# Last prompt head: VectorE sums half of the width instead of a quarter, with a final pass and a store of y by halves

### What does this kernel compute?

```python
ug = u_tab[eidx]
act = jax.nn.gelu(jnp.einsum('td,thkd->thk', xb, ug, preferred_element_type=jnp.float32))
vg = v_tab[eidx]
out = jnp.einsum('thk,thkd->td', gate * act, vg.astype(jnp.float32))
...
y = _layer_norm(DEEPNORM_ALPHA * h + f, ln2_g, ln2_b)
```

### What was edited?

In the last head (the last 16 `v` rows) TensorE multiplies two blocks of 512 columns for each row, and VectorE sums the other 1024 columns; in the head before it the split stays at three blocks and 512 columns. The two heads are written out one after the other in TensorE's stream. Two identity matmuls add VectorE's sum to banks 2 and 3. For the second tile the statistics of banks 0 and 1 no longer wait for these. The last pass of the norm and the store of y go by halves of the width, for both prompt tiles.

```diff
-        quarter = at(lo_sx, 512)
+        rest = at(lo_sx, HALF)
...
             for a in range(PT):
-                sp.wait_ge(y_ready, a + 1)
-                sp.dma_start(O["y"][a * P:(a + 1) * P, :], yt).then_inc(y_out, 16)
-            sp.wait_ge(y_out, (2 + PT) * 16)
+                for c in range(2):
+                    sp.wait_ge(y_ready, 2 * a + c + 1)
+                    sp.dma_start(O["y"][a * P:(a + 1) * P, c * HALF:(c + 1) * HALF],
+                                 yt[:, c * HALF:(c + 1) * HALF]).then_inc(y_out, 16)
+            sp.wait_ge(y_out, (2 + 2 * PT) * 16)
...
-                    with pe.Fori(0, LAG) as h:
-                        head(h, EXPERTS + (PH - LAG) * PTOP, 3)
+                    head(0, EXPERTS + (PH - LAG) * PTOP, 3)
+                    head(0, EXPERTS + (PH - 1) * PTOP, 2)
                     pe.wait_ge(quarter_used, VRING + LAG * PTOP)
-                    pe.matmul(ps[:, b0 + 3, :], ident, quarter, start=False, stop=True,
-                              skip_group_check=True).then_inc(quarter_done, 1)
+                    for q in range(2):
+                        ins = pe.matmul(ps[:, b0 + 2 + q, :], ident, rest[:, q * 512:(q + 1) * 512], start=False,
+                                        stop=True, skip_group_check=True)
+                    ins.then_inc(quarter_done, 1)
...
-                STT(quarter, vb[v][:, 3 * 512:], wgt[:, e:e + 1], quarter, ALU.mult, ALU.add).then_inc(quarter_used, 1)
+                lo = 512 if n < ROWS - PTOP else 0
+                STT(rest[:, lo:], vb[v][:, HALF + lo:], wgt[:, e:e + 1], rest[:, lo:], ALU.mult,
+                    ALU.add).then_inc(quarter_used, 1)
...
                 for q in range(4):
+                    if a and q == 2:
+                        dve.wait_ge(quarter_done, 1)
                     ins = dve.bn_stats(bns[:, q, :], f[:, q, :])
...
-                dve.wait_ge(y_out, 16 * (2 + a))
+                dve.wait_ge(y_out, 16 * (2 + 2 * a))
...
-                STT(yt, yt, lnr[:, 1:2], b2, ALU.mult, ALU.add).then_inc(y_ready, 1)
+                for c in range(2):
+                    one = slice(c * HALF, (c + 1) * HALF)
+                    STT(yt[:, one], yt[:, one], lnr[:, 1:2], b2[:, one], ALU.mult, ALU.add).then_inc(y_ready, 1)
...
-                    dve.memset(quarter, 0.0).then_inc(quarter_used, VRING)
+                    dve.memset(rest, 0.0).then_inc(quarter_used, VRING)
...
-            dve.wait_ge(quarter_done, 1)
             second_norm(1)
```

### Where does the old version spend its time?

One profiled execution on the slowest core, in us unless ns is written; L12 is line 12 of the kernel. 1 busy time (PEld: TensorE's weight loads), 2 busy tenths in 40 slices (PEclk: granted clock), 3 DMA queues, 4 the chain that ended last, 5 costly groups with the idle time before them and its releaser, 6 DMA issues.

```text
span 2675.1 us, 24049 instructions
## 1 busy us (share of the span) xinstructions
PE 2223.6 (83%) x9018; PEld 1304.8 (49%) x9018; DVE 1522.6 (57%) x2405; ACT 199.0 (7%) x376; POOL 883.0 (33%) x828
## 2 busy tenths in 40 slices
PE   8999999987779999798996778777767777677778
PEld 6666667642228888687882223233223332233223
DVE  7799830100027666766677665566665766655654
ACT  0111120210000100001111000000000000000000
POOL 0111111110001443431536445454434454445441
PEclk9999999999889999899998999999999999999999
DMA  5233377889998999997899999999999999999997
GB/s 209 97 123 119 112 271 271 314 319 419 376 369 356 405 422 422 421 421 328 329 368 401 422 422 421 422 414 421 415 422 413 414 418 418 419 422 415 415 421 298
DMA packets 138516, 955.27 MB, mean 357 GB/s; under 512 B 16448, under 2 KB 19264, under 8 KB 29888
## 3 DMA queue, kind: packets, MB, share of 16 engines
q0 software_dynamic: 101376, 725.66, 65.9%
q1 hardware_dynamic: 37056, 228.53, 21.7%
HBM read 946.23 MB, written 6.85 MB: 356 GB/s over the span
## 4 chain that ended last, share of the span: by engine, by line
DMA 41%; PE 27%; DVE 17%; POOL 7%; issue 7%; ACT 1%; SPq 0%; DVEq 0%; POOLq 0%; ACTq 0%
DMA arena<-in_peer_u,arena 30%; PE ps L573 7%; PE ps L550 6%; POOL arena L1402 6%; DVE arena L1812 5%; DMA arena<-in_peer_v,arena 5%; DMA arena<-in_w 5%; PE ps L635 4%; PE ps L1010 3%; PE ps L784 2%; PE ps L717 1%; DVE arena L1741 1%; POOL arena L1375 1%; DVE arena L1683 1%; DMA arena<-in_cache 1%
## 5 line engine op out<-in xcount | busy, mean ns | idle before, releaser
L1010 PE MATMUL ps<-arena 128*128 128x512 f32 x1984 | 929.2, 620 | 318.3 <-DVE arena L1826 308.8
L1812 DVE CUSTOM_DVE_ANT_0 arena<-arena 128x2048 f32<-128x2048 f32 x256 | 586.4, 2291 | 455.6 <-DMA arena<-in_peer_u,arena 455.4
L1010 PEld LDWEIGHTS ps<-arena 128*128 128x128 f32 x1984 | 379.2, 198 | 867.4 <-issue 867.1
L550 PE MATMUL ps<-arena 128*128 128x256 f32 (+1 forms) x2560 | 572.9, 385 | 21.4 <-DVE arena L1782 19.3
L550 PEld LDWEIGHTS ps<-arena 128*128 128x128 f32 x2560 | 487.9, 192 | 98.7 <-DVE arena L1782 21.3
L1402 POOL DMA_INDIRECT arena<-in_peer_u,arena x256 | 324.5, 1268 | 608.2 <-DVE arena L1812 561.6
L1402 POOL DMA_INDIRECT arena<-in_peer_v,arena x256 | 296.3, 1158 | 107.4 <-issue 71.6
L573 PE MATMUL ps<-arena 128*128 128x320 f32 x768 | 216.3, 437 | 0.0
L1375 POOL DMA_INDIRECT arena<-in_peer_u,arena x64 | 88.1, 1377 | 359.8 <-DVE arena L1710 193.9
L1755 DVE SCALAR_TENSOR_TENSOR arena<-arena 128x2048 f32<-128x2048 f32 x63 | 148.3, 2354 | 79.6 <-DMA arena<-in_peer_v,arena 75.3
L1741 DVE CUSTOM_DVE_ANT_0 arena<-arena 128x2048 f32<-128x2048 f32 x64 | 146.2, 2294 | 64.6 <-DMA arena<-in_peer_u,arena 64.2
(11 more groups left out here) (256 smaller groups left out, 1392.3 us busy)
## 6 DMA issues: line engine op xcount, KB each, us to landing
arena<-in_w SPq DMA_DIRECT2D x188, 1024.0 KB, 8.1
arena<-in_cache POOLq DMA_DIRECT2D x48, 768.0 KB, 8.2
arena<-in_cache POOLq DMA_DIRECT2D x16, 1024.0 KB, 7.8
arena<-in_w SPq DMA_DIRECT2D x16, 768.0 KB, 8.5
arena<-in_peer_u,arena POOLq DMA_INDIRECT x320, 17.3
arena<-in_peer_v,arena POOLq DMA_INDIRECT x320, 18.5
out_kv<-arena SPq DMA_DIRECT2D x4, 960.0 KB, 11.5
arena<-in_xT SPq DMA_DIRECT2D x4, 640.0 KB, 7.8
```

The lines of the kernel that those rows point to most:

```text
L550: ins = pe.matmul(out, lhs(k), rhs(k), start=(k == 0), stop=(k == n - 1))
L1010: ins = pe.matmul(ps[:, b0 + q, :], diag[:, e % DIAGS, :], vb[v][:, q * 512:(q + 1) * 512], start=False, stop=True, skip_group_check=True)
L1812: dve.tensor_tensor_reduce(ub[k], ub[k], htok[n // EXPERTS], 1.0, 0.0, ALU.mult, ALU.add, act_[:, place:place + 1]).then_inc(u_used, 1)
```

### How long did it take before?

| | us |
|---|---|
| median of 3 runs | 2672.87 |
| lowest, highest run | 2669.93, 2674.02 |
| span of the profiled execution | 2675.1 |
| PE busy | 2223.6 (83%) |
| DVE busy | 1522.6 (57%) |
| POOL busy | 883.0 (33%) |

### What was expected?

Row transfers, one each 2.46 us, were taken as the limit, with TensorE close behind. Statistics ending 3.8 us sooner plus 1.0 us net from pass and store gave 4.8 us (0.18%): 2668.1 us, range 2665.0 to 2671.5.

### Faster or slower?

About level: a run takes 0.26% less time than it did.

| | before | with the change |
|---|---|---|
| first measurement, median us | 2674.02 (9 runs, 2669.93 to 2679.34) | 2667.50 (9 runs, 2664.99 to 2670.83) |
| ratio, 95% interval | | 0.9974, 0.9965 to 0.9984 |
| span of the profiled execution | 2675.1 | 2665.7 |
| last landing (VectorE starts on the last row) to the end of the span | 18.9 | 14.3 |
| TensorE's end of the last row, after that landing | 5.2 | 2.06 |

The kernel is faster by 0.26%, 7.0 us by the ratio (2674.02 * 0.0026). The end after the last landing is 4.5 us shorter in the traces; that alone would be a ratio of 0.9983, inside the interval.

What follows compares the result with a forecast made beforehand.

Steps and rivals of the forecast that it cites:

- 13.8 us of matmuls: Last head, TensorE: two blocks instead of three save 16 times 0.86 us on paper, most of it of no use.
- End of the last row and of the identity matmuls: After the last landing (2656.2): TensorE ends the row at about 2658.0, two identity matmuls take 1.7 us, to 2659.7.
- Two statistics beneath the identity matmuls: Second tile: first two statistics run beneath the identity matmuls; the other two take 1.25 us, to 2661.0 instead of 2664.8.
- Last pass and store by halves: Kernel's end: the pass costs about 0.2 us more, the final 0.5 MB store 1.2 us less; net 1.0 us.
- The strongest rival, a slower kernel: Last row and identity matmuls at half speed after pauses, gathers 5 us later: ends near 2676 us; slower by over 0.2%, 0.06.
- the 2.6 us of the one profile: Last row before the change: TensorE ends 5.2 us after the landing, where its own work on it is 2.6.
- The most likely case: Whole kernel: time within 0.2% of before, chance 0.56; faster by over 0.2% was given 0.38.

### Why the forecast of 4.8 us less was about right, and what it left out

The change was forecast to take 4.8 us (0.18%) off the end. It measured 7.0 us in the first set of runs (ratio 0.9974, 0.9965 to 0.9984) and 5.6 us in a second one (0.9979, 0.9968 to 0.9989); the traces show 4.5 us where the change acts. The main cause of the gain is that the last head no longer ends with TensorE behind the transfers: from the start of VectorE's sum of the last row, which is its landing, TensorE ended that row after 2.06 us instead of 5.2. With the second identity matmul paid (0.86 us) that is 2.3 of the 4.5 us. The rest is the order of the statistics (1.2 us) and the last pass and store by halves (1.0 us).

- **The transfers, not TensorE's work, set what could be gained.** The forecast took 13.8 us of matmuls off TensorE and counted only its lag and the shorter last row. This held. Row transfers stayed 2.46 us apart, TensorE now pauses before each row, and with the split alone (statistics, last pass and store as before) the end was 2.4 us shorter. With the split in the last 8 rows only, and so half of the matmuls moved, the end was as short as with 16: 14.4 us after the last landing against 14.3.
- **End of the last row and of the identity matmuls.** Forecast 3.5 us after the landing (2659.7 less 2656.2), measured 3.79: TensorE started 0.11 us after VectorE, where 0.08 was left for it, and the row of four records took 1.95 us, not 1.72. This is the mis-sized term, and most of the difference between 4.8 and 4.5.
- **Two statistics beneath the identity matmuls.** Forecast 1.25 us; with all four statistics behind them again the end was 1.2 us longer. Identity matmuls took 1.73 us with or without VectorE reading PSUM.
- **Last pass and store by halves.** Forecast 1.0 us net; from the end of the statistics to the end of the span it is 9.2 us instead of 10.3, and put alone into the old kernel the two took 1.0 us off the stretch in its trace. The two half passes cost 0.13 us more than a whole one (0.2 forecast), the store's landing came 1.1 us sooner (1.2 forecast).
- **The strongest rival, a slower kernel,** was a clock at half level in the last rows, as TensorE would now pause before each. It did not come: the pauses are 0.5 us and not the 0.75 that were forecast, the granted clock was 1.00 throughout the last head, and the rows of four records took 1.95 us each. The busy times of a stretch of the last head (us, busy us and instructions of each engine, granted clock, DMA share, GB/s) in the kernel with the change:

```profile
2615.00:2653.00 38.00, 30.65 (x65) 10.94 (x64) 22.65 (x31) 0.00 (x0) 8.91 (x9) 1.00 0.88 367
```

- **What the forecast left out: TensorE's lag is not one number.** It took the 2.6 us of the one profile. In two of eight traces (both with fewer rows at the new split) the row after the last `u` row ran at a granted clock of 0.50, behind a pause of 2.1 to 2.2 us, and TensorE carried 1.7 us more of lag from there on. In the other six the row ahead of it had run slow (4.35 to 4.51 us), so that the pause was only 0.46 to 0.62 us and the row itself at full pace. With the new split in the last 4 rows 1.3 us of it reached the end (15.6 us after the last landing), with 8 rows none (14.4). A kernel with three blocks a row, where TensorE loses 0.1 us a row, has nothing that would take it back. That the old kernel pays this in some of its executions, and the change saves it there, is argued: neither profile of the old split fell on it. At a quarter of the executions it would be some 0.4 us of mean, an estimate from these eight traces.

The most likely case was given as a gain within 0.2%, and the first measurement was 0.26%. Between the traced 0.17% and the measured 0.26% and 0.21% the intervals decide nothing: both hold 0.17%. The means of all 50 timed executions of the old kernel and all 19 of the changed one differ by 5.8 us, with 4.4 to 7.2 as the 95% range (an estimate from the single times), so the traced 4.5 us lies at its lower end, and whether the gain holds up to 2.7 us more stays open. The 9.4 us between the first two profiles are no evidence for more. 4.9 of them lie ahead of the last landing, and 3.9 already ahead of ScalarE's gelu of the first prompt head, at 1406.7 and 1402.8 us, in code that the change doesn't touch. Over eight traces that landmark lay between 1400.1 and 1406.7 us without relation to what was changed or to the timed ratio: the old kernel with the last pass and the store alone by halves had it 6.6 us early and measured a ratio of 0.9994. From it to the last landing the old split took 1248.7 and 1249.5 us, and the new ones 1248.2 to 1249.9. Where this scatter comes from was not looked into.

### What carries over to other kernels?

An engine that trails a stream of transfers at nearly their pace is worth only its lag: take work off it until it waits for each transfer, and no further. Here 8 rows did what 16 did. With 4 rows one execution kept 1.3 us of lag to the end, as the lag differed by 1.7 us between executions, though the timed median of that kernel (ratio 0.9972) was no worse. What stands behind the last landing (last row, reduction, last pass, store) is serial and pays in full, so order it by what is ready first and let the store of one half run beneath the work on the other. Changes of this size are read in the stretch that they act on: 50 executions of the old kernel alone lay between 2669.16 and 2680.23 us, more than twice the 4.5 us apart.

### What did the runs show of the hardware?

With the new split in the last 4 rows, a pause of 2.17 us on TensorE was followed by a row at a granted clock of 0.50 (at 2595.31 us: 1.7 us lost), and a pause of 2.15 us in the same execution by a row at full pace (at 2590.33 us: 2.81 us for six records). The pauses of about 0.5 us before each of the last 14 rows at the full new split were followed by no slow row in any of four traces (1.95 or 1.96 us each). VectorE's statistics of two PSUM banks beside TensorE's matmuls into two others slowed neither: two banks took 1.30 us and four records 1.73 us, with the other engine at work and without.
